# A two-layer hybrid diffusion backbone: squares of the norms in the stage ahead, evacuation of the norms by two engines, and a first stage that does not wait for the input rows

### What is the reference?

```python
def _modulate(x, g, shift, scale):
    return _rmsnorm(x, g) * (1.0 + scale) + shift

def _layer(x, ctx, c_act, cctx_act, p, cos, sin, last):
    sh1, sc1, g1, sh2, sc2, g2 = jnp.split((c_act @ p['w_mod'] + p['b_mod'])[:, None, :], N_MOD, axis=-1)
    csh1, csc1, cg1, csh2, csc2, cg2 = jnp.split(cctx_act @ p['w_mod'] + p['b_mod'], N_MOD, axis=-1)
    h = _modulate(x, p['norm1'], sh1, sc1)
    hc = _modulate(ctx, p['norm1'], csh1, csc1)
    y, yc = _token_mixers(h, hc, p, cos, sin, last)      # window, neighbourhood and gated linear attention, merge
    x = x + g1 * y
    h2 = _modulate(x, p['norm2'], sh2, sc2)
    if last:
        return x + g2 * _peer(h2.reshape(B * S, D), p).reshape(B, S, D), ctx
    ctx = ctx + cg1 * yc
    hc2 = _modulate(ctx, p['norm2'], csh2, csc2)
    out = _peer(jnp.concatenate([h2.reshape(B * S, D), hc2.reshape(B * L, D)], axis=0), p)   # 128 rows gathered per token
    x = x + g2 * out[:B * S].reshape(B, S, D)
    ctx = ctx + cg2 * out[B * S:].reshape(B, L, D)
    return x, ctx
```

### Which lines change?

The group order and the row buffers of the mod stage let the product of the next unit run ahead of the turn of the last one. Only the identity is loaded ahead of the weights; the input rows go behind the third unit and the other constants behind the fourth. The squares of the norms are taken in the stage ahead (mod, merge, expert), into two PSUM banks. VectorE evacuates the first half of each tile and ScalarE the second. In the second norm the back transpose of a tile follows the forward transpose of the next.

```diff
@@ -152,6 +152,12 @@
     order = []
     for r, run in enumerate(RUNS):
         mine = [n for n, u in enumerate(UNITS) if u["run"] == r]
+        if run[0] == "mod" and mine:
+            order.append((mine[0], 0))
+            for n, after in zip(mine, mine[1:] + [None]):
+                order += [(after, 0)] if after is not None else []
+                order.append((n, 1))
+            continue
         if run not in R_LEVEL:
             order += [(n, j) for n in mine for j in range(UNITS[n]["groups"])]
             continue
@@ -197,6 +203,26 @@
 ENTER = {0: {3: 0, 0: 1, 1: 2}, 1: {2: 0, 1: 1, 0: 2}}
 
 
+def norm_batches(kind, l):
+
+    if kind == "norm1" and l > 0:
+        return [(0, NT - 1), (NT - 1, NT)]
+    return [(0, NT if kind == "norm1" else q_tiles(l))]
+
+
+def norm_turns(kind, l):
+
+    n = NT if kind == "norm1" else q_tiles(l)
+    if kind == "norm1":
+        return [(i, False) for i in range(n)]
+    order = [(0, False)]
+    for i in range(n):
+        if i + 1 < n:
+            order.append((i + 1, False))
+        order.append((i, True))
+    return order
+
+
 def signals(r):
 
     kind, l = RUNS[r]
...
 
+        squared = banks[:, 512 * 6:512 * 8]
+
...
@@ -468,9 +497,7 @@
 
         @block.sync
         def _(sp):
-            for name, dst in (("ident", ident[:, :]), ("turn", turn[:, :]), ("iota", iota[:, :]),
-                              ("cos", cos[:, :, :]), ("sin", sin[:, :, :])):
-                sp.dma_start(dst, t[name]).then_inc(S["const_in"], 16)
+            sp.dma_start(ident[:, :], t["ident"]).then_inc(S["ident_in"], 16)
             for n in range(len(UNITS)):
                 if n >= RING:
 
@@ -487,16 +514,20 @@
                     sp.dma_start(slot_view(n)[:, KC:KC + wo.shape[1], :], wo).then_inc(ring_in[n % RING], 16)
                 else:
                     sp.dma_start(slot_view(n), unit_source(n)).then_inc(ring_in[n % RING], 16)
-                if n == 0:
+                if n == 2:
                     for i, (name, half) in enumerate((("x", 0), ("x", 1), ("ctx", 0), ("ctx", 1))):
                         sp.dma_start(x_sb[:, i, :], t[name][0][P * half:P * (half + 1), :])\
-                            .then_inc(S["const_in"], 16)
+                            .then_inc(S["x_in"], 16)
+                if n == 3:
+                    for name, dst in (("turn", turn[:, :]), ("iota", iota[:, :]), ("cos", cos[:, :, :]),
+                                      ("sin", sin[:, :, :])):
+                        sp.dma_start(dst, t[name]).then_inc(S["const_in"], 16)
             sp.wait_ge(S["phase_end"], 4 * len(RUNS))
             for i in range(LT):
                 sp.dma_start(out[0][P * i:P * (i + 1), :], x_sb[:, i, :]).then_inc(S["out_done"], 16)
             sp.wait_ge(S["out_done"], 16 * LT)
 
-        N_CONST = 9
+        N_CONST = 4
 
 
         @block.gpsimd
...
@@ -625,40 +656,37 @@
                 meet_before(pe, r)
                 if kind == "mod":
                     if l == 0:
-                        pe.wait_ge(S["const_in"], 16 * N_CONST)
+                        pe.wait_ge(S["ident_in"], 16)
                     pe.wait_ge(S["stage_in"], 16 * 14 * (l + 1))
                     nc.tensor.transpose(bank[4][:, 0:P], params[:, :], ident[:, :]).then_inc(S["mod_cols"], 1)
                     pe.wait_ge(S["mod_act_in"], at("mod_act_in", 1))
-                    for n in RUN_MODS[r]:
-                        mod_product(n)
-                        mod_turn(n)
+                    mods, rows = RUN_MODS[r], (mod_row, arena_mod()["row"])
+                    for m, n in enumerate(mods):
+                        if m == 0:
+                            mod_product(n)
+                        if m + 1 < len(mods):
+                            mod_product(mods[m + 1])
+                        mod_turn(n, rows[m % 2])
+                    if l == 0:
+                        pe.wait_ge(S["const_in"], 16 * N_CONST)
+                        pe.wait_ge(S["x_in"], 16 * NT)
                 elif kind in ("norm1", "norm2"):
                     a = arena_norm()
-                    n = NT if kind == "norm1" else nq
-                    for i in range(n):
-                        pe.wait_ge(S["norm_x"], at("norm_x", i + 1))
+                    turns = norm_turns(kind, l)
+                    for p, (i, back) in enumerate(turns):
+                        ready = max(p - 1, turns.index((i, False)) + 1 if back else 0)
+                        if not back:
+                            pe.wait_ge(S["norm_x"], at("norm_x", i + 1))
+                        if ready >= 1:
+                            pe.wait_ge(S["norm_dve"], at("norm_dve", ready))
+                            pe.wait_ge(S["norm_act"], at("norm_act", ready))
                         for half in range(2):
-                            j = 2 * i + half
-                            if j >= 4:
-                                pe.wait_ge(S["norm_h"], at("norm_h", j - 3))
                             for c in range(4):
                                 k = 4 * half + c
-                                last = nc.tensor.transpose(bank[4 + j % 4][:, P * c:P * (c + 1)],
-                                                           a["xn"][:, i % 2, P * k:P * (k + 1)], ident[:, :])
+                                src = hT[:, k, P * i:P * (i + 1)] if back else a["xn"][:, i % 2, P * k:P * (k + 1)]
+                                last = nc.tensor.transpose(bank[4 + 2 * (p % 2) + half][:, P * c:P * (c + 1)],
+                                                           src, ident[:, :])
                             last.then_inc(S["norm_T"], 1)
-                    if kind == "norm2":
-
-                        pe.wait_ge(S["norm_h"], at("norm_h", 2 * n))
-                        for i in range(n):
-                            for half in range(2):
-                                j = 2 * i + half
-                                if j >= 4:
-                                    pe.wait_ge(S["norm_tok"], at("norm_tok", j - 3))
-                                for c in range(4):
-                                    k = 4 * half + c
-                                    last = nc.tensor.transpose(bank[4 + j % 4][:, P * c:P * (c + 1)],
-                                                               hT[:, k, P * i:P * (i + 1)], ident[:, :])
-                                last.then_inc(S["norm_T"], 1)
                 elif kind in ("attnA", "attnB"):
                     br = 0 if kind == "attnA" else 1
                     a = arena_attn(br)
@@ -977,10 +1005,20 @@
                 act.wait_ge(S["group_done"], UNITS[n]["at"][j] + 1)
                 return group_bank(n, j)
 
+            def mod_keep_row(n, row):
+                b = wait_group(n, 0)
+                nc.scalar.copy(row, b[:, :]).then_inc(S["evac_act"], 1)
+
+            def square(i, out):
+                return nc.scalar.activation(out, x_sb[:, i, :], ACT.Square, accum_out=small[:, i:i + 1])
+
             def mod_keep(n):
 
-                b = wait_group(n, 0)
-                nc.scalar.copy(mod_row[:, :], b[:, :]).then_inc(S["evac_act"], 1)
+                mod_keep_row(n, mod_row[:, :])
+                mod_keep_columns(n)
...
@@ -1022,24 +1060,41 @@
                         small_loads(0)
                     act.wait_ge(S["mod_cols"], at("mod_cols", 1))
                     nc.scalar.activation(m["sig"], bank[4][:, 32:48], ACT.Sigmoid).then_inc(S["mod_sig"], 1)
-                    for n in RUN_MODS[r]:
-                        mod_keep(n)
+                    mods, rows = RUN_MODS[r], (mod_row[:, :], m["row"])
+                    for j, n in enumerate(mods):
+                        if j == 0:
+                            mod_keep_row(n, rows[0])
+                        if j + 1 < len(mods):
+                            mod_keep_row(mods[j + 1], rows[(j + 1) % 2])
+                        mod_keep_columns(n)
+                        if j == 1:
+                            act.wait_ge(S["x_in"], 16 * NT)
+                        if j in (1, 2):
+                            for i in (2 * j - 2, 2 * j - 1):
+                                if i >= 1:
+                                    act.wait_ge(S["norm_sq"], i)
+                                square(i, squared).then_inc(S["norm_sq"], 1)
                 elif kind in ("norm1", "norm2"):
                     a = arena_norm()
-                    n = NT if kind == "norm1" else nq
-                    for i in range(n):
-                        last = nc.scalar.activation(a["junk"], x_sb[:, i, :], ACT.Square,
-                                                    accum_out=small[:, i:i + 1])
-                        if i < n - 1:
-                            link(last)
-                    last.then_inc(S["norm_sq"], 1)
-                    act.wait_ge(S["norm_var"], at("norm_var", 1))
-                    nc.scalar.activation(small[:, 8:8 + n], small[:, 4:4 + n], ACT.Sqrt).then_inc(S["norm_std"], 1)
```

(98 more changed lines are left out.)

### What did one profiled run look like?

One profiled execution on the slowest core, in us unless ns is written; L12 is line 12 of the kernel. 1 busy time (PEld: TensorE's weight loads), 2 busy tenths in 40 slices (PEclk: granted clock), 3 DMA queues, 4 the chain that ended last, 5 costly groups with the idle time before them and its releaser, 6 DMA issues. The chain is left out here.

```text
span 3850.5 us, 28574 instructions
## 1 busy us (share of the span) xinstructions
PE 3124.9 (81%) x9562; PEld 1537.3 (40%) x9562; DVE 1966.9 (51%) x4458; ACT 783.5 (20%) x2116; POOL 901.2 (23%) x826
## 2 busy tenths in 40 slices
PE   5989898999796777777777777698998986777776
PEld 3444545444452222222222222344557772222222
DVE  1365534011236676666767665444442146676754
ACT  1245332100211111111111111133332021111111
POOL 0010000000004444444444444101000004444443
PEclk8989999999898999999999999899999998999999
DMA  5112423221209999999999999512533419999998
GB/s 194 34 36 80 175 101 109 82 89 58 69 1 399 421 421 421 413 421 416 412 418 411 421 409 419 237 57 71 206 119 103 143 66 375 421 420 420 411 421 333
DMA packets 226888, 985.58 MB, mean 256 GB/s; under 512 B 18882, under 2 KB 71028, under 8 KB 128436
## 3 DMA queue, kind: packets, MB, share of 16 engines
q0 software_dynamic: 113792, 815.86, 51.7%
q1 hardware_dynamic: 110928, 167.26, 13.0%
q10 hardware_dynamic: 2020, 0.62, 0.1%
HBM read 982.64 MB, written 1.05 MB: 255 GB/s over the span
## 5 line engine op out<-in xcount | busy, mean ns | idle before, releaser
L954 PE MATMUL banks<-ring,arena 128*128 128x512 f32 x1840 | 869.9, 618 | 290.3 <-ACT arena L1285 290.3
L954 PE MATMUL banks<-arena 128*128 128x512 f32 x1232 | 577.1, 612 | 232.7 <-ACT arena L1285 232.5
L1783 DVE SCALAR_TENSOR_TENSOR arena<-ring,arena 128x1024 f32<-128x1024 f32 x460 | 560.3, 1225 | 382.4 <-DMA ring<-in_peer_uv,arena 379.5
L546 POOL DMA_INDIRECT arena<-in_peer_uv,arena x308 | 347.1, 1127 | 1476.9 <-DVEq L1815 1051.8
L546 POOL DMA_INDIRECT ring<-in_peer_uv,arena x460 | 520.8, 1132 | 625.1 <-PE banks L954 604.6
L954 PEld LDWEIGHTS banks<-ring,arena 128*128 128x128 f32 x1840 | 340.0, 194 | 819.1 <-ACT arena L1285 466.6
L1285 ACT ACTIVATE arena<-ident,arena 128x128 f32<-128x128 f32 x768 | 266.3, 394 | 1598.3 <-DVE arena L1790 1598.3
L616 PE MATMUL banks<-hT,ring 128*128 128x512 f32 (+1 forms) x1536 | 531.1, 500 | 2.8 <-ACTq L1289 2.8
L1783 DVE SCALAR_TENSOR_TENSOR arena<-arena 128x1024 f32<-128x1024 f32 x308 | 374.9, 1225 | 268.6 <-DMA arena<-in_peer_uv,arena 266.6
L954 PEld LDWEIGHTS banks<-arena 128*128 128x128 f32 x1232 | 225.4, 192 | 581.8 <-ACT arena L1285 315.5
L616 PEld LDWEIGHTS banks<-hT,ring 128*128 128x128 f32 x1536 | 293.3, 193 | 217.7 <-issue 195.2
(11 more groups left out here) (218 smaller groups left out, 2680.2 us busy)
## 6 DMA issues: line engine op xcount, KB each, us to landing
ring<-in_w_mod SPq DMA_DIRECT2D x24, 2048.0 KB, 9.2
ring<-in_w_in SPq DMA_DIRECT2D x34, 1024.0 KB, 5.4
ring<-in_w_in SPq DMA_DIRECT2D x16, 2048.0 KB, 8.1
ring<-in_w_pq SPq DMA_DIRECT2D x8, 2048.0 KB, 8.4
ring<-in_w_oc SPq DMA_DIRECT2D x8, 1024.0 KB, 7.9
ring<-in_w_out SPq DMA_DIRECT2D x4, 2048.0 KB, 7.9
ring<-in_peer_uv,arena POOLq DMA_INDIRECT x460, 13.7
arena<-in_peer_uv,arena POOLq DMA_INDIRECT x308, 13.6
```

What stands on the lines that cost most here:

```text
L546: pool.indirect_dma_start(out=e["rows"][g % R], out_offset=None, in_=table, in_offset=bass.IndirectOffsetOnAxis(ap=e["idx"][:, i, k % PK:k ...
L954: last = nc.tensor.matmul(bank[i % 2 + 2 * c][:, :], e["diag"][:, g % DB, :], e["rows"][g % R][:, D + 512 * c:D + 512 * (c + 1)], start=(k ...
L1783: v.scalar_tensor_tensor(out=e["junk"][:, g % 2, :], in0=e["rows"][g % R][:, 0:D], scalar=1.0, in1=e["tok"][:, i, :], op0=ALU.mult, op1=AL ...
```

### What were the times without the change?

| what | value |
|---|---|
| median of three runs | 3847.49 us |
| profiled execution: its own time / its span | 3852.3 us / 3850.5 us |
| PE, DVE, ACT, POOL busy | 81%, 51%, 20%, 23% of the span |
| granted TensorE clock, mean | 0.96 |
| DMA, mean over the span | 256 GB/s |
| DMA in slices 13 to 24 and 35 to 39 of 40 (the expert stages) | about 400 to 421 GB/s |
| mod, norm1 of layer 0 | 0 to 48.4 us, 48.6 to 68.8 us |
| norm2 of layer 1 | 3085.1 to 3100.1 us, 15.0 us |

### Did it help?

Run time went down by 0.79%.

The changed kernel took 3818.28 us (median of four runs, 3817.94 to 3819.47) against 3847.47 us (four runs, 3844.01 to 3850.39). The ratio is 0.9921, 95% interval 0.9909 to 0.9932: 29.2 us, or 0.8%, faster. The profiled execution took 3819.5 us with a span of 3817.5 us, so the two traces differ by 33.0 us of span.

The account below looks back on a forecast made before the run. Stages were taken as serial, with the two expert stages, bound by row gathers, holding most of the time unchanged. Savings of 4, 9, 7.5, 10.5 and 4.5 sum to 35.5 us, giving 3812 us; 8 in 10 for 3801 to 3824 us.

Parts of the forecast that it names:

- Stages are serial and a saved microsecond comes off the end: Whole kernel: all engines meet between stages, so a microsecond saved in a mod or norm stage comes off the end.
- The first norm of layer 0, 9 us: Four squares of about 1.2 us leave, VectorE's 32 evacuations are halved with ScalarE: 20.2 to about 11 us.
- The first norm of layer 1, 7.5 us: One square stays and a second root stage on ScalarE holds up its evacuation: 7.5 us saved.
- The second norms, 10.5 and 4.5 us, because interleaved back transposes mostly vanish, evacuation is shared and squares move: Layer 0, four tiles, saves 10.5 us; layer 1, two tiles, 4.5 us; all squares but the last move into merge.
- the first of the reasons: Second norms: back transposes add 6 to 7 us for four tiles, 3.5 us for two; interleaved they mostly vanish.
- The mod stage, 4 us and not 9: Without the input-row wait, weights bind the mod stage: it ends at about 44 instead of 48.4 us, 4 us saved.
- the bound at its end: Mod stage: the stream of weights binds, the fourth unit landing near 36 us before its product and the end.
- the slow start of the DMA: Mod stage: the first 18 us moved only 0.6 + 1.6 + 1.3 MB, so the first weights land at about 13 us.
- The squares inside the gather stage cost nothing: Expert stage: the squares take 3 us of an idle ScalarE and should cost nothing there.
- The slower end that was feared: Layer 0's gather loop: squares delay ScalarE's turn, the stage of some 1250 us runs 4% longer, about 3862 us; slower 0.02.

### Why was the prediction right on the direction and its range, and wrong in three of its steps?

The forecast was 3812 us with a range of 3801 to 3824 us; 3818.3 us were measured, 29.2 us less than before. The main cause of the gain is that the four norm stages became shorter, by 28.5 of the 32.4 us that the changed stages lost in the traces, and within them two things of nearly equal size. One is evacuation by two engines: given back to VectorE alone, with the copies back on ScalarE alone, the norms are 11.4 us longer and the kernel takes 3830.4 us. The other is the squares taken in the stage ahead: with the squares put back, and one stage of roots in every norm, the norms are 10.2 us longer, while the mod stage ends some 1.0 us sooner after its last product began, as two squares no longer stand on ScalarE before its last copy. The kernel then took 3821.7 us, only 3.4 us more, since the stretches between the changed stages were 5.9 us shorter in that trace; what made them so is not shown.

*Stages are serial and a saved microsecond comes off the end.* Right, to within the scatter of the rest. The stretches between them, the same work but for the squares, moved by 0.6 us in sum between the two traces, and by up to 7 us over all eight that were taken; that is wide enough for the step from 32.4 us in the stages to 29.2 us in the medians.

*The first norm of layer 0, 9 us.* Right: 20.4 to 11.1 us, 9.3 us. VectorE's four evacuations a tile take 1.37 us, ScalarE's 1.50 us beside it. The Trainium skill, "TensorEngine Tiling (Array Packing)", section PSUM Bottleneck, says to use both ScalarE and VectorE for PSUM evacuation; the traces agree, with 5.0 us in this stage for sharing alone. The four squares put back cost 4.5 us here.

*The first norm of layer 1, 7.5 us.* The mechanism was named, a second root stage that holds up ScalarE, but its term was mis-sized: 5.9 us. ScalarE does the second square root only after VectorE has scaled three tiles and evacuated two, so it idles 4.63 us and then has all four of its half tiles, 6.0 us, still before it. With one root stage, and the fourth square of 1.2 us ahead of it, the same norm takes 12.65 instead of 14.49 us: the second root stage loses 1.8 us net of the square it hides.

*The second norms, 10.5 and 4.5 us, because interleaved back transposes mostly vanish, evacuation is shared and squares move.* The sizes were a little high, with 9.5 and 3.75 us measured, and the first of the reasons, forecast at 6 to 7 and 3.5 us, was wrong. With all forward turns first and all back turns behind them, the four-tile norm takes 17.1 us against 17.5 us interleaved; and with two tiles the interleaved list is that very list. The four back turns then still take 4.9 us behind the forward ones. What made the stages shorter: sharing, 3.1 and 1.1 us; squares, 3.3 and 0.9 us; the order of turns, 2.0 us with four tiles (22.7 against 20.6 us), and that only while VectorE evacuates alone. With the back turns last, sharing alone is worth 5.6 us (22.7 to 17.1 us), so the two are not separate gains. The rest, 1.1 and 1.75 us, is a difference of measured lengths and was not run by itself; it is left for the dropped rule that no back transpose may begin before the last forward evacuation. Once both engines do both kinds of turn, VectorE's 2.8 us a tile (0.75 scaling, 1.37 evacuation, 0.69 copy) has to be spent in either order.

*The mod stage, 4 us and not 9.* The size was right, 3.9 us, and so was the bound at its end, the stream of weights: the fourth weights, forecast for about 36 us, let the product begin at 37.3 us. Two steps on the way to it missed, and that they did not spoil the size is luck. The prediction had the first weights there at about 13 us and no other wait before TensorE; it started at 20.4 us, because it also waits for fourteen small loads, and the last of them landed then. As far as the trace shows this cost nothing: TensorE still stood 5.61 us for the fourth weights, and the rows ahead of them were being moved until 31.1 us. And the prediction took the slow start of the DMA for a property of the stream of weights; it comes from six of those small loads. Issued behind the first product, they leave 387 GB/s from 12 to 18 us, where seven traces with all of them in front have 168 to 230 GB/s, TensorE starts at 9.4 us, and the stage ends at 42.1 us, where it ends at 43.6 to 44.6 us in five traces without this. What the order of the loads and what the interleaved turns gave of the 3.9 us was not run apart.

*The squares inside the gather stage cost nothing.* Right as far as the traces resolve it: pick and expert of layer 0 take 1463.4 us with them and 1464.5 us without. The slower end that was feared, that stage 4% longer, did not come.

The sum was 35.5 us: 4, 9, 7.5, 10.5 and 4.5. The stages gave 3.9, 9.3, 5.9, 9.5 and 3.75, which is 32.4 us; 1.6 us of the 3.1 us missing lie in the norm with the second root stage, 1.8 us in the second norms, and the first norm of layer 0 gave 0.3 us more than forecast. The 3 us between 32.4 and the 29.2 us of the medians lie within the interval of the ratio.

### What carries over to other kernels?

When a stage is bound by one engine's sum of short instructions, give half of them to an idle engine first; the order in which the rest is done is worth measuring only after that, and it was worth nothing here once the work was shared. A wait that the chain shows is only the last to end: before pricing its removal, look for the next one that ends just before it (here the small loads, at 20.4 us in the changed kernel, behind the rows at 22.5 us in the one before), and ask what the transfers behind it are held up by. Splitting a step into two batches to hide a piece of work can cost more than the piece when a third party stands in line behind the second batch: 1.2 us of square were hidden, and the stage was 1.8 us longer all the same.

### What did the runs show of the hardware?

Six small loads of 260 KB together (four rows of 64 numbers, one of 8 and one of 256, each spread to 128 partitions) slow the large loads that run beside them: 168 GB/s from 12 to 18 us with the DMA engines 0.66 busy, and 215 to 230 GB/s in six other traces with these loads there; with the six moved to a later place, 387 GB/s at 1.05 in that stretch and 184 GB/s at 0.69 from 25 to 29 us, where they now were. With the six in place 0.9 to 1.3 MB less was moved between 12 and 18 us (an estimate: 387 GB/s less 230 or 168, over 6 us), while the queue of the small loads itself moved 0.10 MB in the changed kernel. Why large loads on another queue wait for them was not tried. The Trainium skill, "DMA: Bandwidth & Descriptors", section Bandwidth, calls transfers under 64 KB dominated by their descriptors, beside figures for loads issued from GpSimd; five of these six, issued from ScalarE, are under it, and for the small loads themselves the traces agree, with those 0.10 MB in 6 us.

TensorE's last work in the mod stage, one product and two turns, took 5.2 us from the product's start in the changed kernel and 7.2 us with the six small loads issued later. Windows over it, first of the one, then of the other (engines' busy us, TensorE clock, DMA share, GB/s):

```profile
37.27:42.50 5.23, 5.22 (x32) 2.46 (x32) 0.00 (x0) 1.45 (x3) 0.00 (x0) 0.72 0.54 169
...
33.77:40.92 7.15, 7.14 (x32) 4.08 (x32) 0.00 (x0) 2.22 (x5) 0.00 (x0) 0.50 0.48 137
```

In the first the granted clock was at 0.50, the 1.2 GHz level, when the product began, and at 1.00, the 2.4 GHz level, over the two turns; in the second it stayed at 0.50 to the end. TensorE had stood for 5.61 us ahead of the one and for 9.64 us ahead of the other. The longer wait is not shown to be the cause: in two traces with the unedited first stage the work also took 7.2 us at 0.50, after waits of 6.0 us.

A table load for the square root begins right behind the last square where the squares stand in the same stage, and only after VectorE's variance where they do not: in the first norm of layer 0 the reciprocal then comes 1.61 instead of 1.28 us after the variance.
